# Encoder layer on eight cores: the MLP's first norm finished in rows by VectorE in bf16, bf16 transposes, four down-weight buffers

## The diff under test

For tiles 4 to 15 of each sequence VectorE, after the statistics, makes (z - mean) * g1 in the row and from it the finished h in bf16 in one of two buffers `hb`; TensorE transposes `hb` into one bank of bf16, and ScalarE brings it to `h1T` with one copy. ScalarE's norm becomes a scaling of the row by ALPHA * rstd, and GpSimd only adds the row `c1`. Tiles 0 to 3 keep the old way, with a third GpSimd pass. The rows `g1` and `b1` are broadcast for each sequence; `b1` and `hb` take the place of one of the five down-weight buffers. The comments that name the engine are added here.

```diff
-    g1a = at("g1a", 83392, F32, [D])
+    g1 = at("g1", 83392, F32, [D])
+    b1 = at("b1", 134592, F32, [D])
+    hb = at("hb", 138688, BF16, [2, D])
+    identm = at("identm", 768, BF16, [128])
...
-    wdn = [[at("wdn%d%d" % (s, i), (50624, 58816, 134592, HERE[s], HERE[s] + 8192)[i], BF16, [8, 512])
-            for i in range(5)] for s in range(NSEQ)]
+    wdn = [[at("wdn%d%d" % (s, i), (50624, 58816, HERE[s], HERE[s] + 8192)[i], BF16, [8, 512])
+            for i in range(4)] for s in range(NSEQ)]
...
         def turn_h(s, tt, b=None):
+            if tt >= 4:
+                if s == 0 and tt == 4:
+                    pe.wait_ge(identm_in.sem, identm_in.at(0))
+                pe.wait_ge(d_hb.sem, d_hb.at((s, tt)))
+                bk = take(("h", s, tt), (a_h, (s, tt)), b)[:, :].bitcast(BF16)
+                for dc in range(8):
+                    ins = pe.transpose(bk[:, dc * 128:(dc + 1) * 128], hb[:, tt % 2, dc * 128:(dc + 1) * 128], identm)
+                ins.then_inc(h_tr.sem, h_tr.tick((s, tt, 1)))
+                return
...
         def up(s, tq):
             pe.wait_ge(a_h.sem, a_h.at((s, 4 * tq + 3)))
-            pe.wait_ge(d_h.sem, d_h.at((s, 4 * tq + 3)))
+            if tq == 0:
+                pe.wait_ge(d_h.sem, d_h.at((s, 3)))
...
         def norm(s, tt):                                   # ScalarE
             act.wait_ge(d_st.sem, d_st.at((s, 1, tt, "n")))
+            if tt >= 4:
+                act.wait_ge(d_hb.sem, d_hb.at((s, tt)))
+                act.activation(out=row[s][tt % NROW], in_=row[s][tt % NROW], func=AF.Identity,
+                               scale=st[:, tt % 4, 15:16]).then_inc(a_norm.sem, a_norm.tick((s, tt)))
+                return
...
         def h_out(s, tt):                                  # ScalarE
+            if tt >= 4:
+                act.wait_ge(h_tr.sem, h_tr.at((s, tt, 1)))
+                copy(h1T[:, :, sub * 128:(sub + 1) * 128],
+                     bank[place["h", s, tt]][:, :].bitcast(BF16).rearrange("p (j t) -> p j t", j=8), a_h, (s, tt))
+                return
...
         def stats(s, ln, tt, sb, halves):                  # VectorE
+            if ln == 1 and tt >= 4:
+                dve.tensor_scalar(out=sb[:, 15:16], in0=sb[:, 14:15], scalar1=ALPHA, scalar2=None,
+                                  op0=ALU.mult).then_inc(d_st.sem, d_st.tick((s, ln, tt, "n")))
+                return
...
         def mix(s, tt):                                    # VectorE
             stats(s, 1, tt, st[:, tt % 4], (row[s][r][:, 0:512], row[s][r][:, 512:1024]))
+            if tt < 4:
+                return
...
+            if tt >= 6:
+                dve.wait_ge(h_tr.sem, h_tr.at((s, tt - 2, 1)))
+            z, sb = row[s][r], st[:, tt % 4]
+            dve.scalar_tensor_tensor(out=z, in0=z, scalar=sb[:, 12:13], in1=g1, op0=ALU.subtract,
+                                     op1=ALU.mult).then_inc(d_hb.sem, d_hb.tick((s, tt, "t")))
+            dve.wait_ge(d_hb.sem, d_hb.at((s, tt, "t")))
+            dve.scalar_tensor_tensor(out=hb[:, tt % 2, :], in0=z, scalar=sb[:, 14:15], in1=b1, op0=ALU.mult,
+                                     op1=ALU.add).then_inc(d_hb.sem, d_hb.tick((s, tt)))
 
         def h_out(s, tt):                                  # VectorE
+            if tt >= 4:
+                return
...
         def residual(s, tt):                               # GpSimd
-            pool.wait_ge(h_tr.sem, h_tr.at((s, tt, 1)))
-            pool.tensor_tensor(out=r, in0=r, in1=g1a, op=ALU.mult).then_inc(p_ah.sem, p_ah.tick((s, tt, "g")))
-            pool.wait_ge(p_ah.sem, p_ah.at((s, tt, "g")))
+            if tt >= 4:
+                pool.wait_ge(a_norm.sem, a_norm.at((s, tt)))
+            else:
+                pool.wait_ge(h_tr.sem, h_tr.at((s, tt, 1)))
+                pool.tensor_tensor(out=r, in0=r, in1=g1, op=ALU.mult).then_inc(p_ah.sem, p_ah.tick((s, tt, "g")))
+                pool.wait_ge(p_ah.sem, p_ah.at((s, tt, "g")))
+                pool.tensor_scalar(out=r, in0=r, scalar1=ALPHA, scalar2=None, op0=ALU.mult).then_inc(
+                    p_ah.sem, p_ah.tick((s, tt, "a")))
+                pool.wait_ge(p_ah.sem, p_ah.at((s, tt, "a")))
             pool.tensor_tensor(out=r, in0=r, in1=c1, op=ALU.add).then_inc(p_ah.sem, p_ah.tick((s, tt)))
...
         def load_wdn(s, n):                                # SyncE
-            if n >= 5:
-                tq, c = (n - 5) // 8, (n - 5) % 8
+            if n >= 4:
+                tq, c = (n - 4) // 8, (n - 4) % 8
                 last = c % 4 == 3
-                sp.wait_ge(down_mm.sem, down_mm.at((s, tq, c // 4, 3) if last else (s, n - 5, "chunk")))
+                sp.wait_ge(down_mm.sem, down_mm.at((s, tq, c // 4, 3) if last else (s, n - 4, "chunk")))
...
         def mlp(s):                                        # SyncE
-            for n, (o, e) in enumerate(((g1a, g1a_in), (c1, c1_in))):
-                sp.dma_start(out=o, in_=row_s[:, n * D:(n + 1) * D].to_broadcast([128, D])).then_inc(
-                    e.sem, e.tick(s, 16))
+            for o, i, e in ((g1, gb1_d[0:1, :], g1_in), (c1, row_s, c1_in), (b1, gb1_d[1:2, :], b1_in)):
+                sp.dma_start(out=o, in_=i.to_broadcast([128, D])).then_inc(e.sem, e.tick(s, 16))
...
-                    if fg % 2 == 1:
+                    if fg in (1, 3, 5):
                         load_wdn(s, 8 * tq + fg // 2 + 1)
...
+                load_wdn(s, 8 * tq + 4)
                 load_wdn(s, 8 * tq + 5)
                 load_wdn(s, 8 * tq + 6)
                 load_wdn(s, 8 * tq + 7)
```

More of the change, by code:

```diff
@@ L161, in emit @@
     row1_d = din("row1", [8, 3, 128])
+    gb1_d = din("gb1", [2, D])
     out_d = nc.dram_tensor("out", [NSEQ, S, D], F32, kind="ExternalOutput").ap()
@@ L169, in emit @@
     tab_s = nc.dram_tensor("tab_s", [128, TABW], BF16).ap()
-    row_s = nc.dram_tensor("row_s", [1, 2 * D], F32).ap()
+    row_s = nc.dram_tensor("row_s", [1, D], F32).ap()
     bank = [nc.alloc_psum_tensor("bank%d" % i, [128, 512], F32) for i in range(8)]
@@ L265, in emit @@
     wup_in = [ev("wup_in%d" % i) for i in range(2)]
-    wdn_in = [ev("wdn_in%d" % i) for i in range(5)]
+    wdn_in = [ev("wdn_in%d" % i) for i in range(4)]
     row_in = [ev("row_in%d" % i) for i in range(NROW)]
-    g1a_in, c1_in, row1_in, row_out = ev("g1a_in"), ev("c1_in"), ev("row1_in"), ev("row_out")
+    g1_in, b1_in, c1_in, row1_in, row_out = ev("g1_in"), ev("b1_in"), ev("c1_in"), ev("row1_in"), ev("row_out")
+    identm_in, d_hb = ev("identm_in"), ev("d_hb")
     wout_cast = ev("wout_cast")
@@ L570, in down @@
             return pe.matmul(bk[:, :], hidT[:, fc, sub * 128:(sub + 1) * 128],
-                             wdn[s][(8 * tq + 4 * half + fc // 8) % 5][:, fc % 8, :], start=fc == 0, stop=fc == 31)
+                             wdn[s][(8 * tq + 4 * half + fc // 8) % 4][:, fc % 8, :], start=fc == 0, stop=fc == 31)
         def mlp(s):
@@ L584, in mlp @@
                     n = 8 * tq + g
-                    pe.wait_ge(wdn_in[n % 5].sem, wdn_in[n % 5].at((s, n)))
+                    pe.wait_ge(wdn_in[n % 4].sem, wdn_in[n % 4].at((s, n)))
                     for sub in range(4):
@@ L1043, in mix @@
             stats(s, 1, tt, st[:, tt % 4], (row[s][r][:, 0:512], row[s][r][:, 512:1024]))
+            if tt < 4:
+                return
+            if tt == 4:
+                dve.wait_ge(g1_in.sem, g1_in.at(s))
+                dve.wait_ge(b1_in.sem, b1_in.at(s))
+            if tt >= 6:
[6 more added lines that the diff above has]
+                                     op1=ALU.add).then_inc(d_hb.sem, d_hb.tick((s, tt)))
         def h_out(s, tt):
+            if tt >= 4:
+                return
             sub = tt % 4
@@ L1111, in vector_program @@
         dve.wait_ge(row1_in.sem, row1_in.at(0))
-        dve.tensor_scalar(out=row1[:, 0:2, :], in0=row1[:, 0:2, :], scalar1=ALPHA, scalar2=None,
-                          op0=ALU.mult).then_inc(d_set.sem, d_set.tick("g1a"))
-        dve.wait_ge(d_set.sem, d_set.at("g1a"))
+        dve.tensor_scalar(out=row1[:, 1, :], in0=row1[:, 1, :], scalar1=ALPHA, scalar2=None,
+                          op0=ALU.mult).then_inc(d_set.sem, d_set.tick("b1a"))
+        dve.wait_ge(d_set.sem, d_set.at("b1a"))
         dve.tensor_tensor(out=row1[:, 1, :], in0=row1[:, 1, :], in1=row1[:, 2, :],
@@ L1171, in residual @@
             if tt == 0:
-                pool.wait_ge(g1a_in.sem, g1a_in.at(s))
+                pool.wait_ge(g1_in.sem, g1_in.at(s))
                 pool.wait_ge(c1_in.sem, c1_in.at(s))
-            pool.wait_ge(h_tr.sem, h_tr.at((s, tt, 1)))
-            pool.tensor_tensor(out=r, in0=r, in1=g1a, op=ALU.mult).then_inc(p_ah.sem, p_ah.tick((s, tt, "g")))
-            pool.wait_ge(p_ah.sem, p_ah.at((s, tt, "g")))
+            if tt >= 4:
[7 more added lines that the diff above has]
+                pool.wait_ge(p_ah.sem, p_ah.at((s, tt, "a")))
```

(21 more changed lines are left out.)

## The computation

```python
def reference(x, ...):          # x (16, 2048, 1024) f32, one layer
    mix = _token_mixing(x, ...)             # Fourier and dilated attention branches, gated
    h = _layer_norm(DEEPNORM_ALPHA * x + mix, ln1_g, ln1_b)
    ff = jnp.square(jax.nn.relu(h @ w_up + b_up)) @ w_down + b_down     # 1024 -> 4096 -> 1024
    return _layer_norm(DEEPNORM_ALPHA * h + ff, ln2_g, ln2_b)
```

## Where the time went without the edit

| | us |
|---|---|
| kernel before, median of 3 runs | 2185.23 (2184.06 to 2185.73) |
| span of the profiled execution, slowest core (core 5) | 2207.1 |
| spans of the eight cores in it | 2167.9 to 2207.1 |
| TensorE matmul busy | 2130.7 (97%) |
| VectorE busy | 1050.9 (48%) |
| ScalarE busy | 725.6 (33%) |
| GpSimd busy | 338.1 (15%) |
| share of TensorE in the chain that ended last | 88% |

### Profiler output for the unedited kernel

How to read it: one execution, slowest core, us unless ns; L and a number is a source line. 1 busy time by engine, 2 the same in 40 slices (tenths; PEclk the granted TensorE clock), 3 DMA queues, 4 the chain that set the end, 5 groups by cost and what they waited for, 6 DMA issues and landing times.

```text
span 2207.1 us, 32962 instructions; the slowest of 8 cores (2167.9 to 2207.1 us)
## 1 busy us (share of the span) xinstructions
PE 2130.7 (97%) x11282; PEld 1034.4 (47%) x11282; DVE 1050.9 (48%) x1825; ACT 725.6 (33%) x1276; POOL 338.1 (15%) x299
## 2 busy tenths in 40 slices
PE   6999998999999999999999999989999999999997
PEld 3455555444444444444444555544444444444443
DVE  1225676543534445455242267764345454554533
ACT  2545654222321221322124455532223213122220
POOL 2000000000303214032120000000003140321402
PEclk9999999999988899999999999999999999999998
DMA  9774435777552362724841112155114527245342
GB/s 141 149 86 60 69 59 135 143 134 86 145 191 77 109 218 84 262 91 172 204 125 31 18 35 45 40 135 163 20 20 137 188 86 254 100 162 187 116 165 77
DMA packets 54564, 260.48 MB, mean 118 GB/s; under 512 B 8602, under 2 KB 8754, under 8 KB 34620
## 3 DMA queue, kind: packets, MB, share of 16 engines
q1 hardware_dynamic: 36052, 197.28, 25.9%
q0 software_dynamic: 18352, 61.09, 19.5%
HBM read 299.98 MB, written 38.28 MB: 153 GB/s over the span
## 4 chain that ended last, share of the span: by engine, by line
PE 88%; DMA 5%; DVE 3%; issue 2%; ACT 1%; POOL 1%; SPq 0%; DVEq 0%; POOLq 0%; ACTq 0%
PE bank L570 19%; PE bank L565 17%; PE bank L355 15%; PE bank L500 9%; PE bank L343 8%; PE bank L538 5%; PE bank L522 5%; DMA wup<-wup_s 3%; PE bank L439 3%; PE bank L415 2%; PE bank L469 1%; DMA rbc<-rden_s 1%; PE bank L551 1%; PE bank L390 1%; DMA xs<-x 1%
## 5 line engine op out<-in xcount | busy, mean ns | idle before, releaser
L565 PE MATMUL bank<-h1T,wup 128*128 128x512 bf16 x2048 | 463.2, 389 | 17.8 <-DMA wup<-wup_s 8.9
L570 PE MATMUL bank<-wdn,hidT 128*128 128x512 bf16 x2048 | 460.4, 386 | 0.9 <-ACT xT L646 0.9
L355 PE MATMUL bank<-xT,wqk 128*128 128x512 bf16 x1536 | 355.9, 380 | 0.5
L565 PEld LDWEIGHTS bank<-h1T,wup 128*128 128x128 bf16 x2048 | 202.9, 100 | 276.7 <-issue 76.2
L570 PEld LDWEIGHTS bank<-wdn,hidT 128*128 128x128 bf16 x2048 | 202.9, 99 | 244.6 <-issue 39.2
L1089 DVE TENSOR_SCALAR rr<-bank,pvec 128x512 f32<-128x512 f32 x256 | 191.0, 750 | 258.5 <-PE bank L565 257.5
L801 ACT ACTIVATE hidT<-rr 128x512 bf16<-128x512 f32 x256 | 161.1, 629 | 298.5 <-DVE rr L1089 298.2
L500 PE MATMUL bank<-xT,wg 128*128 128x512 bf16 x1024 | 231.2, 379 | 0.0
L355 PEld LDWEIGHTS bank<-xT,wqk 128*128 128x128 bf16 x1536 | 141.3, 98 | 174.1 <-issue 16.7
L890 DVE TENSOR_TENSOR acc<-bank,acc 65x512 f32<-65x512 f32 (+2 forms) x154 | 128.6, 870 | 129.8 <-PE bank L439 129.1
L729 ACT ACTIVATE PT<-bank 128x448 bf16<-128x448 f32 (+1 forms) x320 | 164.9, 568 | 38.4 <-PE bank L415 30.4
(11 more groups left out here) (96 smaller groups left out, 1752.8 us busy)
## 6 DMA issues: line engine op xcount, KB each, us to landing
wup<-wup_s SPq DMA_DIRECT2D x64, 1024.0 KB, 6.5
wdn<-wdn_s SPq DMA_DIRECT2D x64, 1024.0 KB, 8.1
row<-x SPq DMA_DIRECT2D x32, 512.0 KB, 8.4
out<-row SPq DMA_DIRECT2D x32, 512.0 KB, 2.7
wqk<-wqk POOLq DMA_DIRECT2D x24, 512.0 KB, 6.5
xs<-x POOLq DMA_DIRECT2D x32, 256.0 KB, 7.7
wup_s<-wup POOLq DMA_DIRECT2D x8, 1024.0 KB, 16.9
rbc<-rden_s SPq DMA_DIRECT2D x32, 256.0 KB, 4.8
```

Source lines behind the costliest of these rows:

```text
L355: ins = pe.matmul(bk[:, :], wqk[:, k % 2, which, dc, :], xT[s][:, dc, cs512(tq)], start=dc == 0, stop=dc == 7)
L565: ins = pe.matmul(bk[:, :], wup[:, n % 2, dc, j * 128:(j + 1) * 128], h1T[:, dc, :], start=dc == 0, stop=dc == 7)
L570: return pe.matmul(bk[:, :], hidT[:, fc, sub * 128:(sub + 1) * 128], wdn[s][(8 * tq + 4 * half + fc // 8) % 5][:, fc % 8, :], start=fc == ...
```

## Expected

The prediction took TensorE to bound the MLP. Its terms, -10 us for transposes, +5 for the norm's latency and +2.5 for the late weight chunk, summed to about -2.5 us: 2182.7 us, range 2175 to 2191.

## On the chip

Slower: a run takes 0.95% more time than it did.

| | before | after |
|---|---|---|
| time, us | 2185.23, in the runs beside the change 2183.14 at the least | 2208.37 (2207.57 at the least) |
| ratio, 95% interval | | 1.0095 (1.0054 to 1.0136) |
| span of core 3 in the profiled execution, us | 2179.4 | 2204.3 |
| mean granted TensorE clock, core 3 | 0.994 | 0.985 |
| TensorE matmul busy, core 3, us | 2101.6 | 2106.1 |

The change made the kernel slower by 0.95%, about 21 us, where about 2.5 us faster was forecast. The medians here take in executions in which the cores of one die ran at a lower clock, the ratios and intervals leave these out, and as core 5, the core of the page of before, ran so in its profiled execution, core 3 of both kernels is compared from here on.

A forecast was written before the change was run, and what follows sets the result against it.

The forecast's parts named there:

- TensorE bounds the MLP: In the MLP, TensorE is busy almost without a break, so only what shortens or stops its stream counts.
- bf16 transposes: Transposes of h, 12 of 16 token tiles in each of two sequences: about 0.42 us saved in 24 tiles, 10 us.
- The norm's latency: Before a quarter's last transposes, ScalarE's norm waits for two VectorE passes: 0.8 us more waiting in six quarters, 5 us.
- The eighth weight chunk: Four weight buffers delay its request in `down`; hidden except beside the next sequence's loads, costing about 2.5 us once.
- The strongest way to end slower: Eighth chunk late every quarter, as stores and other cores' reads share memory: 1.5 us in eight quarters, about 2192 us.

## Afterwards

### Why the prediction was wrong

The main cause of the 21 us is a wait of TensorE that the change lengthened, and the half clock that this wait brought with it. At the end of a quarter's first half of `down`, TensorE stops before the transposes of the quarter's last tile: 0.9 us in the kernel before, 2.9 to 3.4 us after, in six quarters (core 3 of the profiled executions: 19.3 us in all against 5.6). On that core the granted clock over the four microseconds behind it is 0.50 to 0.65 of full speed, where it was 1.00 before. With the two edits that take the wait away (transposes in two banks, GpSimd's add moved ahead of the next tile's power) and all the rest of the change in place, the kernel took 2182.31 us, 0.9971 of before (0.9957 to 0.9986), against 1.0095 with the change as it was.

- **TensorE bounds the MLP, and bf16 transposes save 0.42 us in 24 tiles, 10 us.** Right: 0.87 us for eight became 0.45 in the tiles where nothing waits. The saving was there and was lost elsewhere.
- **The norm's latency costs 0.8 us more in each of six quarters, 5 us.** Here the forecast failed. It saw the place, the order of ScalarE's program and the two VectorE passes, but took the first pass at 1.35 us and counted on VectorE perhaps being rid of GpSimd. The change moved the collision instead: GpSimd's add of 2.34 us now starts just ahead of the first pass, by 0.6 us in the first quarter, and the pass takes 2.82 us in the first quarter, 2.69 as the mean of 24. With the add moved out of the way it takes 1.28, and the kernel 2189.58 us. The Trainium skill, GPSIMD Engine Reference, section Key points, says that GpSimd shares its SBUF interfaces with VectorE and that instructions with two SBUF inputs contend; the first pass has two, and the trace agrees with 2.82 us beside the add and 1.28 without it. The wait grew by 13.7 us over the six quarters (19.3 less 5.6), not 5.
- **The clock was in no term of the sum.** This is the second step that failed. Behind the waits of 2.9 to 3.4 us TensorE ran at half clock in all six quarters of core 3, and in 42 of the 48 on eight cores; behind waits of 1.2 to 1.4 us (transposes in two banks alone, 2187.87 us) and 1.4 to 1.7 us (GpSimd's add moved alone) it stayed at full in all 48. So both edits bring more than the wait that they take away: as the mean of the eight cores, two banks took 11.6 us off TensorE's idle time and 9.9 off its busy time, and GpSimd's add moved alone 8.8 and 9.6. On core 3 the six halves of `down` behind these waits took 0.9 to 2.3 us longer than before, 7.2 in all, and the transposes some 0.4 each: about 9.6 us. The Trainium skill, TensorE: Matmul & The Clock Gate, section What's actually happening, says that a quiet array falls back to half its clock and that activity releases it; the rows of the first quarter agree, 0.61 in the stretch behind the wait and 1.00 in the next.
- **The eighth weight chunk hides in every quarter but the one beside the next sequence's loads, 2.5 us once.** Right in its place, too small in size. With four buffers as the only change the kernel took 1.0029 of before (1.0017 to 1.0041), 6 us: one wait of 3.5 us on core 3, as the chunk took 10.4 us to land and not 7.1, and the half clock behind it. The 2.5 us was also more than its own numbers give: 7.1 us to land less 5.3 for the matmuls ahead is 1.8.
- **Not in the forecast at all: the weights for `up`.** As the mean of seven cores (all but core 5) TensorE waited 8.0 us for them before, 13.9 after the change, and 9.1 with four weight buffers as the only change. So some 5 us come with the rest of the change; with the two edits to the order, alone or together, it is still 12.8 to 13.5. On core 3 one such wait, 2.7 us, lies at the start of the second sequence's MLP, behind the third broadcast row, which was put ahead of the row loads. The kernel with both edits has that row too and no such wait there on core 3, and no run took the row alone, so the cause of these 5 us stays open.
- **The strongest way to end slower** was named as late weight chunks in every quarter, 1.5 us in each of eight, at about 2192 us (over the forecast of 2182.7 they would make 2194.7). On core 3 they came late in one of eight.

The sum as it came out: transposes -10, wait before the last transposes +13.7, half clock behind it +9.6, weight buffers +6, waits for the weights of `up` +5: about +24, against 21 measured (the interval of the ratio is 12 to 30 us). It mixes core 3, means of cores and times of whole kernels, so its closeness proves no single term.

### What to carry to other kernels

When work is moved to another engine, write down what the third engine runs at that very moment, and follow the in-order program of each engine one step further: here a copy stood behind an instruction that had just got a longer wait. A bubble on the engine that sets the time isn't priced by its length alone where the trace shows the clock falling behind it; look for the shortest bubble behind which it fell, and for the longest behind which it did not. A change that saves 10 us in many small places can be given back in a few places, one per stage, so the ends of stages are to be checked first.

### What was not expected of the hardware

VectorE and GpSimd, working on SBUF beside each other, don't share by halves here. In the kernel before, a VectorE instruction on one element per partition, 0.16 us otherwise, took 2.23 us beside GpSimd's pass of 2.34, and both ended within 0.05 us of each other; after the change a pass of 1.28 us took 2.82, as if it had begun when GpSimd's was nearly done.

The length of a wait alone doesn't tell whether the clock falls behind it. Taken over the four microseconds behind a wait, the granted clock on core 3 of the kernel before was 0.57 behind a wait of 2.26 us for weights and 1.00 behind one of 2.88; of the two waits of 3.63 us at the start of a sequence's MLP, one was followed by 0.58 and the other by 1.00. In the traces of the six kernels, from 560 us on and without cores 4 and 5 of the kernel before, none of over 400 waits of 0.9 to 1.9 us was followed by less than 1.00, while between 2.0 and 3.9 us either happened. The edits to the order left waits of 1.7 us at most before the last transposes, and the clock stayed at 1.00 behind all of them; the change's own waits of 2.9 to 3.4 us halved it in 42 places of 48.
